# Neighbourhood heads' scores from stacked high and low parts, and the differential stacks loaded in two halves

## The edit

Neighbourhood scores in fp32r, and differential copies one slot at a time.

The projections of the neighbourhood q and k (units 3 and 2) are written in fp32r, and VectorE forms their low parts ("near_low"). GpSimd issues 12 copies in each mixing layer that place two blocks of 64 rows in `o_hi` and `o_lo` and the low part of k by itself in two rows of slots more. A score of a tile of these four heads is then two fp32r matmuls, one of 128 rows and one of 64 rows, in place of one fp32 matmul of 64 rows. The neighbourhood stacks lie in slots that the differential stacks use as well, so these are now loaded in three lots, with one slot for each copy (48 copies a layer in place of 24): 18 copies as soon as the low parts are there, and 6 and then 24 when the scores of item 7 are done. Items 8 and 9 wait for the first lot, 10 and 11 for the second and 12 to 15 for the third.

```diff
--- before.py
+++ after.py
@@ -166,7 +166,7 @@
     def V(*x):
         return [("V", i) for i in x]
 
-    s += unit(0) + unit(1) + unit(2) + [("mla_T",)] + unit(3) + [("mla_B",), ("mla_G",)] + unit(4)
+    s += unit(0) + unit(1) + unit(2) + [("near_low", 2), ("mla_T",)] + unit(3) + [("near_low", 3), ("mla_B",), ("mla_G",)] + unit(4)
     s += S(0, 1) + [("diff_low", 4)] + N(0, 1) + unit(5)
     s += TH(0, 1) + S(2, 3) + [("diff_low", 5)] + N(2, 3) + unit(6)
     s += TH(2, 3) + S(4, 5) + V(0, 1, 2, 3) + [("O", 0)] + S(6, 7) + N(4, 5) + [("O_lo", 0)] + N(6, 7) + unit(7)
@@ -246,6 +246,10 @@
         diff_hi = {4: qg[:, 0, :, :], 5: kg[:, 0, :, :]}
         diff_lo = {4: xn[:, 1, 0:HALF].rearrange("p (c n) -> p c n", c=2), 5: xn[:, 1, HALF:D].rearrange("p (c n) -> p c n", c=2)}
         DIFF_SLOT = [0, 1, 2, 3, 4, 5, 8, 9]
+        near_hi = {2: kg[:, 1, :, :], 3: qg[:, 1, :, :]}
+        near_lo = [{2: pr[:, 7, :, :], 3: pr[:, 6, :, :]}, {2: pr[:, 3, :, :], 3: pr[:, 2, :, :]}]
+        NEAR_SLOT = [4, 5, 8, 9]
+        NEAR_LOW_SLOT = [6, 7, 2, 3]
         sil = pr[:, 0, :, :].rearrange("p a b -> p (a b)")
         act32 = pr[:, 1, :, :].rearrange("p a b -> p (a b)")
         gate32 = pr[:, 4, :, :]
@@ -285,7 +289,8 @@
         band_in = sem("band_in")
         scratch_out, bias_in, bias2_in, na_in = sem("scratch_out"), sem("bias_in"), sem("bias2_in"), sem("na_in")
         na_ready = sem("na_ready")
-        diff_low, diff_in = sem("diff_low"), sem("diff_in")
+        diff_low, diff_in, diff_in1, diff_in2 = sem("diff_low"), sem("diff_in"), sem("diff_in1"), sem("diff_in2")
+        near_low, near_in = sem("near_low"), sem("near_in")
         consts_set, pad_set, vec_done, vec_out = sem("consts_set"), sem("pad_set"), sem("vec_done"), sem("vec_out")
         x_ready, squares, msq_ready, rstd_ready = sem("x_ready"), sem("squares"), sem("msq_ready"), sem("rstd_ready")
         xn_ready, xT_ready, hT_hi, hT_lo = sem("xn_ready"), sem("xT_ready"), sem("hT_hi"), sem("hT_lo")
@@ -603,15 +608,27 @@
                         v = bias_na[:, q, h, :].rearrange("p (a b) -> p a b", a=4)
                         pool.tensor_tensor(v, v, nmask[:, :].unsqueeze(1).broadcast_to([P, 4, 64]), ALU.add).then_inc(na_ready, 1)
 
-            def load_diff(l, n):
-
-                pool.wait_ge(diff_low, 2 * l + n - 3)
+            def load_near(l, n):
+
+                pool.wait_ge(near_low, 2 * l + n - 1)
+                to, parts = (o_lo, (near_hi, near_hi)) if n == 2 else (o_hi, (near_hi, near_lo[l]))
+                for b, part in enumerate(parts):
+                    for r in range(2):
+                        pool.dma_start(to[HD * b:HD * b + HD, NEAR_SLOT[r]:NEAR_SLOT[2 + r] + 1:4, :],
+                                       part[n][HD * r:HD * r + HD].bitcast(F32R)).then_inc(near_in, 16)
+                if n == 2:
+                    for r in range(2):
+                        for c_ in range(2):
+                            pool.dma_start(o_lo[0:HD, NEAR_LOW_SLOT[2 * c_ + r], :],
+                                           near_lo[l][2][HD * r:HD * r + HD, c_, :].bitcast(F32R)).then_inc(near_in, 16)
+
+            def load_diff(n, c_, rows, done):
+
                 to, order = (o_lo, (diff_hi, diff_hi, diff_lo)) if n == 5 else (o_hi, (diff_hi, diff_lo, diff_hi))
                 for b, part in enumerate(order):
-                    for r in range(4):
-                        first, second = DIFF_SLOT[r], DIFF_SLOT[r + 4]
-                        pool.dma_start(to[32 * b:32 * b + 32, first:second + 1:second - first, :],
-                                       part[n][32 * r:32 * r + 32]).then_inc(diff_in, 16)
+                    for r in rows:
+                        pool.dma_start(to[32 * b:32 * b + 32, DIFF_SLOT[4 * c_ + r], :],
+                                       part[n][32 * r:32 * r + 32, c_, :]).then_inc(done, 16)
 
             def mix(l):
 
@@ -619,9 +636,17 @@
                 pool.tensor_tensor(rstd[:, 2:4], msq[:, 2:4], neghalf[:, 0:2], ALU.pow).then_inc(mla_rs, 1)
                 pool.wait_ge(kv_mean, l + 1)
                 pool.tensor_tensor(rstd[:, 4:6], msq[:, 4:6], neghalf[:, 0:2], ALU.pow).then_inc(kv_rsqrt, 1)
+                load_near(l, 2)
                 mask_na(l)
-                load_diff(l, 4)
-                load_diff(l, 5)
+                load_near(l, 3)
+                pool.wait_ge(diff_low, 2 * l + 1)
+                load_diff(4, 0, range(4), diff_in)
+                pool.wait_ge(diff_low, 2 * l + 2)
+                load_diff(5, 0, range(2), diff_in)
+                pool.wait_ge(scores, 16 + 20 * l + 8)
+                load_diff(5, 0, range(2, 4), diff_in1)
+                load_diff(4, 1, range(4), diff_in2)
+                load_diff(5, 1, range(4), diff_in2)
                 pool.wait_ge(d_ms, l + 1)
                 pool.tensor_tensor(drs[:, :], dms[:, :], neghalf[:, :], ALU.pow).then_inc(d_rs, 1)
 
@@ -897,6 +922,8 @@
                             dst = (kg, qg, vg)[kind][:, par].rearrange("p a b -> p (a b)")
                             if n in diff_hi:
                                 dst = diff_hi[n].bitcast(F32R).rearrange("p a b -> p (a b)")
+                            if n in near_hi:
+                                dst = near_hi[n].bitcast(F32R).rearrange("p a b -> p (a b)")
                             scale = 1.0
                             if kind == 1:
                                 scale = (ROPE if g == 1 else HD) ** -0.5
@@ -1482,6 +1509,14 @@
                         i = ev[1]
                         second = 8 <= i < 16 and i % 2
                         normal(i0 + i, T, neglam[:, l:l + 1] if second else None)
+                    elif k == "near_low":
+
+                        n = ev[1]
+                        dve.wait_ge(proj_out, p0 + n - 1)
+                        dve.scalar_tensor_tensor(out=near_lo[l][n].bitcast(F32R).rearrange("p a b -> p (a b)"), in0=bank[mix_bank(n)][:, :],
+                                                 scalar=1.0 if n == 2 else HD ** -0.5,
+                                                 in1=near_hi[n].rearrange("p a b -> p (a b)"),
+                                                 op0=ALU.mult, op1=ALU.subtract).then_inc(near_low, 1)
                     elif k == "diff_low":
 
                         n = ev[1]
@@ -1812,6 +1847,15 @@
                 for qt in range(2):
                     w = P if causal and qt == 0 else T
                     mm = pe.matmul(bank[i % 2][:, qt * T:qt * T + w], q[:, qt * P:(qt + 1) * P], k[:, 0:w], start=True, stop=True)
+                mm.then_inc(scores, 1)
+
+            def near_scores(i, slot, low_slot, bank_free):
+
+                pe.wait_ge(bank_free, i - 1)
+                for qt in range(2):
+                    dst = bank[i % 2][:, qt * T:(qt + 1) * T]
+                    pe.matmul(dst, o_hi[:, slot, qt * P:(qt + 1) * P], o_lo[:, slot, :], start=True, stop=False)
+                    mm = pe.matmul(dst, o_hi[0:HD, slot, qt * P:(qt + 1) * P], o_lo[0:HD, low_slot, :], start=False, stop=True)
                 mm.then_inc(scores, 1)
 
             def transpose_head(q, i, causal):
@@ -1995,7 +2039,7 @@
                             mm = pe.matmul(bank[2 + h // 2][0:HD, (h % 2) * T:(h % 2 + 1) * T], wukv[:, h, 0, :], latT[:, 2, :],
                                            start=True, stop=True)
                         mm.then_inc(mla_g, 1)
-                        pe.wait_ge(proj_out, p0 + 1)
+                        pe.wait_ge(near_low, 2 * l + 1)
                         for t in range(TT):
                             mm = pe.matmul(bank[6][:, t * T:(t + 1) * T], latT[:, 2, tile(t)], wukv[:, :, 1, :], start=True, stop=True)
                         mm.then_inc(mla_g, 1)
@@ -2011,13 +2055,22 @@
                             pe.wait_ge(proj_out, p0 + 3 * g + 2)
                             par = (g + 1) % 2
                             if g == 1:
-                                pe.wait_ge(diff_in, 16 * 24 * (l + 1))
+                                if i < 10:
+                                    pe.wait_ge(diff_in, 16 * 18 * (l + 1))
+                                elif i < 12:
+                                    pe.wait_ge(diff_in1, 16 * 6 * (l + 1))
+                                else:
+                                    pe.wait_ge(diff_in2, 16 * 24 * (l + 1))
                                 q, kk = o_hi[0:96, DIFF_SLOT[i - 8], :], o_lo[0:96, DIFF_SLOT[i - 8], :]
                             else:
                                 h = i % 4
                                 rows = slice((h % 2) * HD, (h % 2) * HD + HD)
                                 q, kk = qg[rows, par, h // 2, :], kg[rows, par, h // 2, :]
-                        scores_of(i0 + i, q, kk, False, exped if 2 <= i < 6 else maxed)
+                        if 4 <= i < 8:
+                            pe.wait_ge(near_in, 16 * 12 * (l + 1))
```

(3 more changed lines are left out.)

## What the kernel has to compute

```python
def neighborhood_attention(q, k, v, rpb):
    ...
        s = jnp.einsum('bqhd,brqchd->bhqrc', q_row, k_nb).astype(jnp.float32) * scale + bias.astype(jnp.float32)
        p = jax.nn.softmax(s.reshape(B, H, GRID_W, wr * NA_COLS), axis=-1).reshape(s.shape)
        return jnp.einsum('bhqrc,brqchd->bqhd', p.astype(v.dtype), v_nb)
    ...
def diff_attention(q, k, v, lam, lam_init, subln_g, table):
    ...
        s = jnp.einsum('bqhcd,bkhcd->bchqk', q_blk, k).astype(jnp.float32) * scale + bias[None, None]
        p = jax.nn.softmax(s, axis=-1)
        a = p[:, 0] - lam * p[:, 1]
    ...
    for l in range(DEPTH):
        h = rms_norm(x, attn_norm[l])
        proj = h @ w_in[l]
        qa, ka, va, qb, kb, vb, qc, kc, vc, cq, ckv, kr = jnp.split(proj, split_points, axis=-1)
        o_a = neighborhood_attention(...)
        ...
        mix = jnp.concatenate([o_a, o_b, o_c, o_d], axis=-1)
        x = x + mix @ w_o[l]
```

## Baseline

| | before |
|---|---|
| median of 3 runs | 1138.64 us (1138.57 to 1138.67) |
| the profiled execution's own time | 1138.89 us |
| its span | 1137.1 us |
| TensorE matmul (PE), busy | 1124.5 us (99%) |
| TensorE weight load (PEld), busy | 980.3 us (86%) |
| VectorE (DVE), busy | 777.6 us (68%) |
| ScalarE (ACT), busy | 535.2 us (47%) |
| GpSimd (POOL), busy | 60.6 us (5%) |
| mean granted TensorE clock | 0.997 of full speed |

### Its profile

One profiled execution on the slowest core, in us unless ns is written; L12 is line 12 of the kernel. 1 busy time (PEld: TensorE's weight loads), 2 busy tenths in 40 slices (PEclk: granted clock), 3 DMA queues, 4 the chain that ended last, 5 costly groups with the idle time before them and its releaser, 6 DMA issues. The chain is left out here.

```text
span 1137.1 us, 17014 instructions
## 1 busy us (share of the span) xinstructions
PE 1124.5 (99%) x6620; PEld 980.3 (86%) x6620; DVE 777.6 (68%) x1007; ACT 535.2 (47%) x706; POOL 60.6 (5%) x99
## 2 busy tenths in 40 slices
PE   9999999999999999999999999999999999999997
PEld 7888888898888888879988888888899988888886
DVE  6866666756667666677676676666766866766665
ACT  5533333556654334444585533343446755333332
POOL 1000000000000000002400000000034000000000
PEclk9999999999999999999999999999999999999999
DMA  8765556664356555668733465656676244665551
GB/s 254 263 203 196 179 197 206 222 202 149 111 168 222 184 187 182 205 160 250 202 124 114 164 222 185 187 183 209 175 240 155 88 148 133 214 208 185 184 184 37
DMA packets 170297, 207.04 MB, mean 182 GB/s; under 512 B 20708, under 2 KB 153188, under 8 KB 170243
## 3 DMA queue, kind: packets, MB, share of 16 engines
q1 hardware_dynamic: 166226, 202.89, 55.9%
q0 software_dynamic: 4016, 3.42, 1.7%
HBM read 201.98 MB, written 1.16 MB: 179 GB/s over the span
## 5 line engine op out<-in xcount | busy, mean ns | idle before, releaser
L654 ACT ACTIVATE whi<-raw 128x2048 fp32r<-128x2048 f32 x176 | 336.4, 1914 | 381.3 <-PE bank L1561 246.8
L973 DVE TENSOR_TENSOR wlo<-raw,whi 128x2048 fp32r<-128x2048 f32 x171 | 391.9, 2293 | 159.4 <-ACT whi L654 159.3
L1557 PE MATMUL bank<-h_both,whi 128*128 128x512 f32 x1280 | 304.6, 390 | 0.0
L1557 PEld LDWEIGHTS bank<-h_both,whi 128*128 128x128 f32 x1280 | 237.7, 188 | 47.7
L1531 PE MATMUL bank<-whi,o_hi 128*128 128x512 f32 x448 | 176.3, 393 | 0.0
L1532 PE MATMUL bank<-wlo,o_hi 128*128 128x512 f32 x448 | 174.9, 390 | 0.0
L1533 PE MATMUL bank<-whi,o_lo 128*128 128x512 f32 x448 | 174.4, 389 | 0.0
L1561 PEld LDWEIGHTS bank<-h_both,wlo 128*128 128x128 f32 x1280 | 164.1, 191 | 6.2
L1561 PE MATMUL bank<-h_both,wlo 128*128 128x256 f32 x1280 | 166.0, 283 | 0.0
L1533 PEld LDWEIGHTS bank<-whi,o_lo 128*128 128x128 f32 x448 | 84.1, 188 | 18.0
L1531 PEld LDWEIGHTS bank<-whi,o_hi 128*128 128x128 f32 x448 | 84.3, 188 | 17.6 <-issue 1.3
(11 more groups left out here) (195 smaller groups left out, 1228.5 us busy)
## 6 DMA issues: line engine op xcount, KB each, us to landing
raw<-in_w_gate_up SPq DMA_DIRECT2D x44, 1024.0 KB, 5.1
raw<-in_w_down SPq DMA_DIRECT2D x44, 1024.0 KB, 4.9
raw<-in_w_gate SPq DMA_DIRECT2D x22, 1024.0 KB, 5.3
raw<-in_w_up SPq DMA_DIRECT2D x22, 1024.0 KB, 5.3
raw<-in_w_in SPq DMA_DIRECT2D x20, 1024.0 KB, 6.5
raw<-in_w_o SPq DMA_DIRECT2D x12, 1024.0 KB, 4.9
raw<-in_w_kv SPq DMA_DIRECT2D x8, 1024.0 KB, 5.4
raw<-in_w_q SPq DMA_DIRECT2D x4, 1024.0 KB, 5.4
```

The costliest lines, as they stand in the source:

```text
L654: act.activation(whi[:, s, :], raw[:, s, :], ACT.Copy).then_inc(hi_ready, 1)
L973: dve.tensor_tensor(wlo[:, s, :], raw[:, s, :], whi[:, s, :].bitcast(F32), ALU.subtract).then_inc(lo_ready, 1)
L1557: pe.matmul(bank[bk + jj][:, :], hi[:, kc, jj * P:(jj + 1) * P], h_both[:, kc, :, :].rearrange("p a t -> p (a t)"), start=(kc == 0), stop= ...
```

## A guess before measuring

TensorE was taken to bound the kernel; a gain of about 0.4 us on the scores and a 2.8 us wait for GpSimd's copies summed to +2.4 us, giving 1141.0 us, between 1139.0 and 1142.6 us.

## Timing with the edit

Run time went up by 0.94%.

The changed kernel takes 1150.15 us (median of 5 runs, 1149.69 to 1150.26) where the kernel before takes 1138.67 us. The ratio is 1.0094, with a 95% interval of 1.0083 to 1.0105, so it is slower by 9.5 to 12.0 us. The forecast was 1141.0 us. The profiled executions have spans of 1137.1 and 1147.9 us, and the 10.8 us between them can be found in two places.

What follows compares the result with a forecast made beforehand.

Steps and rivals of the forecast that it cites:

- That TensorE bounds the kernel in the mixing layers: Mixing layers: TensorE, with 99% of the span, has no idle time worth naming; only its score matmuls and waits count.
- That eight fp32r products cost 0.96 us a pair and save 0.4 us in all: Neighbourhood scores: eight fp32r matmuls at 0.12 us replace 1.07 us a pair, saving 0.11 us each, about 0.4 for four.
- That TensorE waits 2.8 us in two layers for the last copies, at item 12: Item 12: last copies land at 590.3 to 590.8, TensorE arrives at 589.15; waits 1.1 to 1.7 us a layer.
- The other side that was named: GpSimd's one-slot copies issue or land faster (0.45 us each), no wait, 1138.2 us; chance of within 0.2%: 0.43.
- The low parts on VectorE: Extra low parts on VectorE come many microseconds ahead of their readers and cost nothing.

## Looking back

### Why the prediction was wrong: two costs that it did not have, and a wait that did not come

**The cause.** The change made the kernel slower (by 10.8 us between the two profiled executions) for two reasons of about the same size, neither of which is a wait for the new copies. First, each score of the neighbourhood heads became a 128-row product followed by a 64-row one, and in this alternation TensorE starts each product 0.31 us after the last, where products of 128 rows alone start 0.12 us apart. A pair of heads went from 1.07 to 2.49 us, 5.4 us in two layers. With the same products reordered so that the row count changes half as often, a pair took 1.82 to 1.90 us; with both products at 128 rows it took 1.06 to 1.13 us and the kernel 1145.34 us. Second, GpSimd's closing drain went from 4.93 us for 52 copies to 10.80 us for 124, and all engines wait for it at the end. The kernel before with 72 one-row copies added had the same drain within 4 ns and took 1145.15 us against 1139.2 us; the changed kernel with a drain added in GpSimd's idle time took 1144.05 us.

**That TensorE bounds the kernel in the mixing layers: right**, and it is why the first cost passed to the end whole. What was wrong is that only TensorE's work and waits were counted. The trace of the kernel before had the answer: the result had landed and SyncE was at the closing barrier at 1136.2 us, yet the engines passed it at 1137.0 us, because GpSimd's drain lasted until 1136.9 us. GpSimd's drain was already the last thing to end, by 0.7 us, so each microsecond added to it was a microsecond of the kernel. A GpSimd that is 5% busy was on the path.

**That eight fp32r products cost 0.96 us a pair and save 0.4 us in all: wrong, the main step that failed on TensorE.** They cost 2.49 us a pair, a loss of 5.4 us in all. The 0.12 us was read from products of 96 rows beside ones of 128 rows and carried over to an alternation of 128 and 64 rows. The trace of before held a warning: eight transposes took 0.96 us in front of a 64-row product (567.58 to 568.54) and 0.79 us in front of a 96-row one (588.36 to 589.15), 0.17 us more in front of 64 rows than of 96 (the two products also differ in type, fp32 and fp32r, so it was a warning and no price). The changed pair has seven such changes inside and one at its end, and 0.96 + 8 x 0.17 = 2.3 us would have been the estimate; a pair took 2.49 us. The Trainium skill, "TensorEngine Tiling (Array Packing)", Key Properties, says that changing the tiling mode, and not just the tile, drains TensorE. If products of 128 and of 64 rows stand in two such modes, the trace agrees, with 0.15 to 0.19 us more for each change; that the time goes into a drain no trace here shows. With both products at 128 rows the scores did get cheaper by 0.22 us in a layer, as forecast, but TensorE lost this again in a wait for the copies.

**That TensorE waits 2.8 us in two layers for the last copies, at item 12 (the first scores that need them): wrong in size, and in the changed kernel the wait was not there.** Copies of one slot took 0.495 us to issue and 1.7 us to land, where 0.525 and 2.4 us had been carried over from copies of two slots. The last one landed at about 591.3 us (its issue began at 589.57), and TensorE came to item 12 at 591.42 us, only 0.1 us behind it. The order of the events was right and the terms were mis-sized: 0.9 us in the issue of 30 copies and 0.7 us in the landing, against 0.3 us by which the issue began after the scores' end (574.94 to 575.23). That there was no wait at all was close: with both products at 128 rows TensorE waited 0.22 us there in the first layer and 0.17 us in the second, each time until 0.09 us after the last copy had landed, and nearly all of the 0.44 us gained on the scores was lost again.

**The other side that was named**, faster copies, no wait and so a time within 0.2% of before, came half true: the copies were faster and the wait was gone, but the two costs that had not been counted decided the time.

**The low parts on VectorE: as said, free.** They appear in no wait of TensorE.

### What to carry to other kernels

Before a score or any product is split in two, compare the row counts of the parts and of their neighbours: padding a 64-row product to 128 rows with a second copy of its operand cost eight copies in all and took the kernel from 1150.15 to 1145.34 us. Count GpSimd's copies as work at the end of the kernel, about 0.08 us for each of up to 124 here, and look at which engine's closing drain ends last; if it is GpSimd's, a drain in its idle time hides that work (1150.15 to 1144.05 us here). The two remedies together were not run. When a forecast says "off the critical path", follow the path to the closing barrier.

### What the runs showed of the hardware that was not expected

GpSimd's drain was 0.66 us with no copies since the last drain, 4.93 us with 52, 10.80 us with 124 and 11.13 us with 132. The first three lie on a line of 0.082 us a copy. The last does not: eight more copies added 0.33 us in place of 0.65 us, as if only 128 were counted (0.66 + 128 x 0.0818 = 11.13 us, an estimate). That is one point; whether there is such a limit was not tested. The Trainium skill, "VectorE: DVE Perf Modes", The DRAIN you can't avoid, tells of drains from a program's preamble and postamble that take about 12 ns on every engine. SyncE's closing drain, 13 ns in every trace, agrees; GpSimd's, 0.66 to 11.13 us, does not, and here the measurement decides. Whether the closing drains of this kernel are the ones that the page means, no trace shows.
